# The expert tile's TensorE order: gate, last tile's turn, next rows, last tile's down, up, with separate signals for gate and up weights

### What is the reference?

```python
# D_MODEL = 1024, D_EXPERT = 256, N_EXPERTS = 32, two experts per token
for e in range(N_EXPERTS):
    he = jax.nn.silu(hf @ w_gate[e]) * (hf @ w_up[e])
    out = out + combine[:, e:e + 1] * (he @ w_down[e])
```

### What does the change do?

The block of gate and up is parted. TensorE's tile is now: gate of tile t, turn of tile t-1's product, turn of tile t+1's rows, down of tile t-1, up of tile t. Gate and up of a tile share one PSUM bank, and tiles alternate between banks 2 and 3; the turned product goes back into its own tile's bank. Gate and up weights have a semaphore each per buffer, and buffers are released by `gate_done` and `up_done` apart. SyncE issues a tile's gate loads first and then its up loads. The silu can run as soon as gate is done, and VectorE's order follows TensorE's.

```diff
--- before.py
+++ after.py
...
@@ -484,13 +485,15 @@
 
             sp.wait_ge(hist_ps, 2)
 
-            def load_gu(r, e):
-                b, h = r // 2, r % 2
-                sp.dma_start(WG[b][h].rearrange("p k n -> p (k n)"), w_gate[e].rearrange("o p n -> (o p) n")).then_inc(gu_full[r], 16)
-                sp.dma_start(WU[b][h].rearrange("p k n -> p (k n)"), w_up[e].rearrange("o p n -> (o p) n")).then_inc(gu_full[r], 16)
+            def load_g(r, e):
+                sp.dma_start(WG[r // 2][r % 2].rearrange("p k n -> p (k n)"), w_gate[e].rearrange("o p n -> (o p) n")).then_inc(wg_full[r], 16)
+
+            def load_u(r, e):
+                sp.dma_start(WU[r // 2][r % 2].rearrange("p k n -> p (k n)"), w_up[e].rearrange("o p n -> (o p) n")).then_inc(wu_full[r], 16)
 
             def load_first(n):
-                load_gu(n, slice(n, n + 1))
+                load_g(n, slice(n, n + 1))
+                load_u(n, slice(n, n + 1))
                 sp.dma_start(WD[n // 2][n % 2], w_down[n:n + 1].rearrange("o p k n -> (o p) k n")).then_inc(wd_full[n], 16)
 
             load_first(0)
@@ -500,17 +503,18 @@
             load_first(2)
             load_first(3)
 
-            def load_owned(at, r):
+            def owned_by_place(at):
                 at = slice(at, at + 1) if isinstance(at, int) else ds(at, 1)
-                e = sp.value_load(owner[0:1, at], min_val=0, max_val=NE - 1)
-                load_gu(r, ds(e, 1))
+                return ds(sp.value_load(owner[0:1, at], min_val=0, max_val=NE - 1), 1)
 
             def over(i, t, b):
-                sp.wait_ge(gu_done, cnt(i, t, 1, -2))
+                sp.wait_ge(up_done, cnt(i, t, 1, -2))
                 sp.sem_inc(loads_begun)
                 for h in range(2):
                     at = 2 * (t - 1) + h
-                    load_owned(at if i is None else i * 2 + at, later(t)[0] + h)
+                    e = owned_by_place(at if i is None else i * 2 + at)
+                    load_g(later(t)[0] + h, e)
+                    load_u(later(t)[0] + h, e)
 
             sp.wait_ge(routed, 1)
             for p in range(2):
@@ -518,9 +522,14 @@
             for s in range(2):
                 sp.dma_start(g2b[s], mod_vec(5, P, s)).then_inc(g2_in, 16)
             sp.wait_ge(owned, 1)
-            for n in range(4, LOADS):
-                sp.wait_ge(gu_done, last_use[n - 4])
-                load_owned(unit_of(n), n % 4)
+            for t in range(1, ALWAYS + 1):
+                new = [(n, owned_by_place(unit_of(n))) for n in in_tile[t] if n >= 4 and unit_of(n) // 2 == t - 1]
+                for n, e in new:
+                    sp.wait_ge(gate_done, last_use[n - 4])
+                    load_g(n % 4, e)
+                for n, e in new:
+                    sp.wait_ge(up_done, last_use[n - 4])
+                    load_u(n % 4, e)
 
             sp.dma_start(gfb, a["g_final"].rearrange("(o n) -> o n", o=1).to_broadcast([P, D])).then_inc(fin_in, 16)
             for s, rows in ((0, P), (1, NSAMPLE)):
@@ -851,24 +860,30 @@
                     pe.wait_ge(full_of[r0 + h], cnt(i, t, per // 2, per // 2 * more))
                 return [r0, r0 + 1]
 
-            def gate_up(i, t, b):
-
-                slots = weights(i, t, gu_full, 32)
+            def hidden(b, slots, buf, n):
+                rows = SLOTS // len(slots)
+                for k in range(KT):
+                    for h, r in enumerate(slots):
+                        last = pe.matmul(PS[h * rows:(h + 1) * rows, 2 + b, n * DE:(n + 1) * DE],
+                                         hG[:, b, k * SLOTS + h * rows:k * SLOTS + (h + 1) * rows], buf[r // 2][r % 2][:, k, :],
+                                         start=(k == 0), stop=(k == KT - 1))
+                return last
+
+            def gate_half(i, t, b):
+                slots = weights(i, t, wg_full, 16)
                 pe.wait_ge(hg_ready, cnt(i, t, 2))
-                rows = SLOTS // len(slots)
-                for n, buf in enumerate((WG, WU)):
-                    for k in range(KT):
-                        for h, r in enumerate(slots):
-                            last = pe.matmul(PS[h * rows:(h + 1) * rows, 2, n * DE:(n + 1) * DE],
-                                             hG[:, b, k * SLOTS + h * rows:k * SLOTS + (h + 1) * rows], buf[r // 2][r % 2][:, k, :],
-                                             start=(k == 0), stop=(k == KT - 1))
-                last.then_inc(gu_done, 1)
-
-            def turn_hidden(i, t):
+                hidden(b, slots, WG, 0).then_inc(gate_done, 1)
+
+            def up_half(i, t, b):
+                slots = weights(i, t, wu_full, 16)
+                pe.wait_ge(sil_ready, cnt(i, t))
+                hidden(b, slots, WU, 1).then_inc(up_done, 1)
+
+            def turn_hidden(i, t, b):
                 pe.wait_ge(he_ready, cnt(i, t))
                 pe.sem_inc(turns_begun)
                 for k in range(2):
-                    last = pe.transpose(PS[:, 3, k * SLOTS:(k + 1) * SLOTS], he[:, k * P:(k + 1) * P], ident[:, :])
+                    last = pe.transpose(PS[:, 2 + b, k * SLOTS:(k + 1) * SLOTS], he[:, k * P:(k + 1) * P], ident[:, :])
                 last.then_inc(he_ps, 1)
 
             def down(i, t, b):
@@ -884,20 +899,23 @@
                 last.then_inc(down_done, 1)
 
             def expert_tile(i, t, b):
-                gate_up(i, t, b)
+                gate_half(i, t, b)
+                turn_hidden(i, t - 1, 1 - b)
                 turn_rows(i, t + 1, 1 - b)
                 down(i, t - 1, 1 - b)
-                turn_hidden(i, t)
+                up_half(i, t, b)
 
             def expert_tiles(first, last):
                 turn_rows(None, first, slot(first))
-                gate_up(None, first, slot(first))
+                gate_half(None, first, slot(first))
                 turn_rows(None, first + 1, slot(first + 1))
-                turn_hidden(None, first)
+                up_half(None, first, slot(first))
                 tiles(pe, first + 1, last - 1, expert_tile, ALWAYS - 2 if first == 1 else 0)
-                gate_up(None, last, slot(last))
+                gate_half(None, last, slot(last))
+                turn_hidden(None, last - 1, slot(last - 1))
                 down(None, last - 1, slot(last - 1))
-                turn_hidden(None, last)
+                up_half(None, last, slot(last))
+                turn_hidden(None, last, slot(last))
                 down(None, last, slot(last))
 
             pe.wait_ge(routed, 1)
@@ -1124,9 +1142,11 @@
                 act.wait_ge(t_ps, cnt(i, t))
                 act.activation(hG[:, b, 0:512], PS[:, 0, :], ACT.Copy).then_inc(hg_ready, 1)
 
-            def swish_gate(i, t):
-                act.wait_ge(gu_done, cnt(i, t))
-                act.activation(sil, PS[:, 2, 0:DE], ACT.Silu).then_inc(sil_ready, 1)
+            def swish_gate(i, t, b):
+                act.wait_ge(gate_done, cnt(i, t))
+                if t >= 2:
+                    act.wait_ge(he_ready, cnt(i, t, 1, -1))
+                act.activation(sil, PS[:, 2 + b, 0:DE], ACT.Silu).then_inc(sil_ready, 1)
 
             def scale_g2(i, t, b):
 
...
@@ -1590,13 +1610,14 @@
                 dve.wait_ge(t_ps, cnt(i, t))
                 dve.tensor_copy(hG[:, b, 512:1024], PS[:, 1, :]).then_inc(hg_ready, 1)
 
-            def gate_hidden(i, t):
+            def gate_hidden(i, t, b):
                 dve.wait_ge(sil_ready, cnt(i, t))
-                dve.tensor_tensor(he, PS[:, 2, DE:2 * DE], sil, ALU.mult).then_inc(he_ready, 1)
-
-            def take_hidden(i, t):
+                dve.wait_ge(up_done, cnt(i, t))
+                dve.tensor_tensor(he, PS[:, 2 + b, DE:2 * DE], sil, ALU.mult).then_inc(he_ready, 1)
+
+            def take_hidden(i, t, b):
                 dve.wait_ge(he_ps, cnt(i, t))
-                dve.tensor_copy(heT.rearrange("p k s -> p (k s)"), PS[:, 3, 0:2 * SLOTS]).then_inc(het_ready, 1)
+                dve.tensor_copy(heT.rearrange("p k s -> p (k s)"), PS[:, 2 + b, 0:2 * SLOTS]).then_inc(het_ready, 1)
 
             def select_g2(i, t, b):
                 dve.wait_ge(g2_scaled, cnt(i, t))
@@ -1611,23 +1632,23 @@
                 dve.tensor_tensor(Y[:, b, :], PS[:, 4 + 2 * b:6 + 2 * b, :].rearrange("p h n -> p (h n)"), gsel[b], ALU.mult).then_inc(y_dve, 1)
 
             def expert_tile(i, t, b):
-                gate_hidden(i, t)
+                take_hidden(i, t - 1, 1 - b)
                 take_rows(i, t + 1, 1 - b)
                 weigh(i, t - 1, 1 - b)
-                take_hidden(i, t)
+                gate_hidden(i, t, b)
                 select_g2(i, t, b)
 
             def expert_tiles(first, last, peeled):
                 take_rows(None, first, slot(first))
-                gate_hidden(None, first)
                 take_rows(None, first + 1, slot(first + 1))
-                take_hidden(None, first)
+                gate_hidden(None, first, slot(first))
                 select_g2(None, first, slot(first))
```

(16 more changed lines are left out.)

### What does the profiler show before the change?

One profiled execution on the slowest core, in us unless ns is written; L12 is line 12 of the kernel. 1 busy time (PEld: TensorE's weight loads), 2 busy tenths in 40 slices (PEclk: granted clock), 3 DMA queues, 4 the chain that ended last, 5 costly groups with the idle time before them and its releaser, 6 DMA issues. The chain is left out here.

```text
span 939.1 us, 12130 instructions
## 1 busy us (share of the span) xinstructions
PE 837.4 (89%) x4994; PEld 610.1 (65%) x4994; DVE 504.8 (54%) x754; ACT 191.3 (20%) x286; POOL 156.5 (17%) x152
## 2 busy tenths in 40 slices
PE   2899999999999999899999999628999988797776
PEld 1588887345999999798777544625666655454432
DVE  1427999999999735703755344661333331312236
ACT  4211121101225213821200022101111111111003
POOL 1000000000033345342322000011222221211110
PEclk9899999999999999999999999558999989989899
DMA  9932232211223313459899580614999999999926
GB/s 320 304 95 79 56 89 90 90 45 45 79 62 96 96 46 90 123 193 309 300 329 331 205 350 24 277 61 171 414 406 416 414 417 378 391 388 411 381 76 249
DMA packets 112600, 204.16 MB, mean 217 GB/s; under 512 B 9484, under 2 KB 68212, under 8 KB 104350
## 3 DMA queue, kind: packets, MB, share of 16 engines
q1 hardware_dynamic: 94192, 159.36, 47.8%
q10 hardware_dynamic: 12830, 34.93, 9.6%
q0 software_dynamic: 5520, 9.06, 2.6%
HBM read 199.49 MB, written 14.84 MB: 228 GB/s over the span
## 5 line engine op out<-in xcount | busy, mean ns | idle before, releaser
L862 PE MATMUL PS<-arena 128*64 128x256 f32 (+1 forms) x1056 | 148.6, 411 | 31.6 <-issue 26.5
L1295 DVE SCALAR_TENSOR_TENSOR arena<-arena,VT 128x574 f32<-128x574 f32 x240 | 175.2, 817 | 0.0
L862 PEld LDWEIGHTS PS<-arena 128*64 128x64 f32 (+1 forms) x1056 | 107.3, 157 | 68.1 <-issue 41.9
L1699 POOL TENSOR_TENSOR wL<-arena,wH 128x1024 fp32r<-128x1024 f32 x32 | 82.6, 2604 | 373.1 <-ACT wH L1002 373.1
L552 PE MATMUL PS<-arena 128*128 128x272 f32 x512 | 120.6, 399 | 1.6 <-DVE arena L1257 1.6
L552 PEld LDWEIGHTS PS<-arena 128*128 128x128 f32 x512 | 99.2, 194 | 22.6 <-issue 1.6
L1595 DVE TENSOR_TENSOR arena<-PS,arena 128x256 f32<-128x256 f32 x19 | 8.1, 425 | 141.5 <-ACT arena L1129 141.5
L619 PE MATMUL PS<-gH,wH 128*128 128x272 f32 x384 | 80.2, 290 | 1.9 <-DVE wL L1277 1.2
L619 PE MATMUL PS<-gH,wL 128*128 128x272 f32 x384 | 79.8, 289 | 0.0
L619 PE MATMUL PS<-gL,wH 128*128 128x272 f32 x384 | 79.7, 289 | 0.0
L882 PE MATMUL PS<-arena 128*64 128x512 f32 (+1 forms) x264 | 69.1, 597 | 1.4 <-DVE arena L1599 1.4
(11 more groups left out here) (276 smaller groups left out, 978.4 us busy)
## 6 DMA issues: line engine op xcount, KB each, us to landing
arena<-w_gate SPq DMA_DIRECT2D x32, 1024.0 KB, 11.2
arena<-w_up SPq DMA_DIRECT2D x32, 1024.0 KB, 16.7
arena<-w_down ACTq DMA_DIRECT2D x28, 1024.0 KB, 15.2
arena<-w_ada SPq DMA_DIRECT2D x12, 2048.0 KB, 10.4
arena<-w_in SPq DMA_DIRECT2D x40, 512.0 KB, 5.2
arena<-w_ada_f SPq DMA_DIRECT2D x4, 2048.0 KB, 8.9
arena<-x_prompt SPq DMA_DIRECT2D x8, 512.0 KB, 8.2
arena<-w_in SPq DMA_DIRECT2D x4, 1024.0 KB, 6.4
```

Of the source, the lines that this page charges most:

```text
L862: last = pe.matmul(PS[h * rows:(h + 1) * rows, 2, n * DE:(n + 1) * DE], hG[:, b, k * SLOTS + h * rows:k * SLOTS + (h + 1) * rows], buf[r / ...
L1295: dve.scalar_tensor_tensor(out=total, in0=src, scalar=tap, in1=total, op0=ALU.mult, op1=ALU.add).then_inc(conv_step, 1)
L1699: pool.tensor_tensor(wL2[q % 2][:, m], WP[q % 2][:, m], wH2[q % 2][:, m], ALU.subtract).then_inc(gw_split, 1)
```

### How fast was the old version?

| | before |
|---|---|
| measured time | 937.46 us (935.69 to 938.75) |
| profiled execution, own time / span | 940.93 / 939.1 us |
| PE, DVE, ACT, POOL busy | 89%, 54%, 20%, 17% |
| mean granted TensorE clock | 0.949 |
| L862, gate and up matmuls: busy / idle before | 148.6 / 31.6 us |
| L882, down matmuls: busy / idle before | 69.1 / 1.4 us |
| L1129, silu: busy / idle before | 7.3 / 210.2 us |
| HBM read / written | 199.49 / 14.84 MB |

### Faster or slower?

Change in run time: -0.39%.

The changed kernel takes 935.08 us (median of 20 runs, 931.59 to 939.64), the kernel before on the same chip 939.0 us (935.16 to 943.84). The ratio is 0.9961, 95% interval 0.9949 to 0.9974: about 3.9 us faster, half of the 8 us forecast from the first time of before, 937.46.

A forecast was written before the change was run, and what follows sets the result against it. The prediction took the DMA engines to bound most of the expert stage. Gains of 2.5 us (head), 3 us (idleness) and 7.5 us (tail), partly taken back, were put at 8 us: 929.5 us, range 924 to 935.

The forecast's parts named there:

- The DMA engines set the pace, not TensorE: In most of the expert stage, weight transfers rather than matmuls limit the time; the bytes do not change.
- Head and idleness: Expert stage: first gate load leaves after half the first block, 2.5 us; earlier gate-buffer release fills most of 3 us DMA dips.
- The tail: Stage end: work after the last up weights arrive falls from 18.5 to about 11 us, 7.5 us less.
- The 5 us taken back at the end: Stage end: the last down pass waits for down weights landing about 893.5 us less 5 us, and gains overlap; 8 us remain.
- The gains of 13 us: Expert stage, before the cut to 8 us: 2.5 us at its start, 3 us of DMA dips, 7.5 us at its end.
- Where TensorE is full the new order adds no wait: Full stretches of the expert stage: each product and copy hides under a half block or a row turn; no added wait.
- the first two terms: Expert stage: 2.5 us from the earlier first gate load and 3 us of DMA dips, most of it filled.
- The way to a slower end: Two short waits per tile drop the clock; last up half and down at 1.2 GHz, about 941 us; slower: chance 0.05.

The follow-up runs named there:

- the second set of the change: The changed kernel run again without edit, beside the kernel before on the same chip: 936.03 us (12 runs) against 938.05, ratio 0.9974.

### Why was the prediction half right?

**The main cause.** The expert stage is set by the stream of expert weights, and the change is faster because less of TensorE's work is left once the last up weights have landed. In the profiles it fell from 18.6 to 11.3 us, because the last tile's gate half and part of the down of the tile ahead of it are done by then. The last up weights themselves came no sooner: 250.05 us after the stage's first gate half, against 249.43 before. 7.3 us less 0.6 is the 6.7 us by which the profiled stage got shorter, and the medians show 3.9 us of it (939.0 to 935.08). A part of the possible gain is held back by the order in which SyncE issues the loads: it issues a tile's gate loads and then its up loads in one queue, so a load whose buffer is free can stand behind a wait for one that is not. With the loads issued in the order in which buffers come free the kernel took 931.68 us, 4.35 us under the changed kernel on the same chip (936.03) and 0.72% under the kernel before (938.05).

**"The DMA engines set the pace, not TensorE": right.** With 22 MB fewer down weights and all of TensorE's work left in, the time was 902.17 us, and TensorE's waits for gate and up weights, 23.0 us in the change, were gone.

**Head and idleness, 2.5 + 3 us by which the last up weights were to be in sooner: this step failed.** As DMA work both terms came. The first gate load left 5.4 us after the first gate half began, in place of 10.9; 12 us into the stage 1.6 MB more had been moved than before (4 us at 400 GB/s), and after 240 us 2.4 MB more (6 us, where 5.5 were forecast). The dip from 792 to 804 us was filled (DMA share 0.87 to 1.00), less a new one from 672 to 684 us (1.01 to 0.95). But the last up weights landed 0.6 us later, not 5.5 us sooner. The prediction took every byte moved sooner as a gain for the last up weights. The new order also ran the down of tile 17 sooner, so that the last tile's down loads left at 870.55 us in place of 882.57, and with them most of their 2 MB now went ahead of the last up weights: behind the landing of these 0.9 MB were moved, against 2.6 MB before. This is read from the bytes of the profiles (the second profile of the change has the same figures); no run held the down loads back, so how much sooner the up weights would then land is not shown.

The prediction also gave each load the moment at which its own buffer comes free, and did not follow the one queue that issues them. The second gate load, whose buffer came free together with the first one's, waited behind an up load until 647.24 us, and a later up load left 16.2 us after its buffer was free. With the loads issued as buffers come free the last up weights landed 1.5 us sooner with the new order on TensorE (248.6 against 250.05 us) and 3.2 us sooner with the old one (248.3 against 251.5). Even that is only 0.8 to 1.2 us sooner than the 249.43 us of before.

**The tail, 18.5 to about 11 us after the last up weights: right, in part by luck.** It is 11.3 us. The prediction took the gate half and tile 18's down as done before the weights arrive, and then 4.8 us for the up half, which is half of a block at a lower granted clock. The up half took 3.65 us, but it had to wait 1.8 us for tile 18's down, because the last gate half began only at 878.30 us, when its own weights were in. From there on 19.3 us of work ran with waits only for copies, so in the change it is the last gate weights that TensorE waits for last. With the loads issued as buffers come free that gate half ran sooner and faster, the up half began 0.2 us after its weights had landed, and 9.7 us stood behind them.

That the new order matters is shown by its absence: with signals and loads apart, the loads issued as buffers come free, and the old order on TensorE, the kernel took 936.58 us against 938.52 for before, by the ratios 3.8 us more than the same loads with the new order, and 14.4 us stood behind the landing of the last up weights. The order alone does not do it: with a tile's gate and up loads waited for together, and both released after the up half, the kernel took 951.65 us, 13.6 us more than before. The prediction left out that an up buffer now comes free later within a tile, since two turns and a down stand ahead of the up half.

**The 5 us taken back at the end: this did not come.** The gains of 13 us were cut to 8, because the last down weights were to land about 893.5 us less 5 us, read from the 46% of DMA share between 888 and 900 us before the change, and to hold up the last down pass. In the kernel before they landed at 898.11 us, since the transfers thin out, and in the change at 890.87. The last down pass began at 893.90 us, and its only wait was 1.12 us for VectorE's copy. "Where TensorE is full the new order adds no wait" held: after its first gate half the stage has, beside the waits for weights, 2.4 us of waits, all in its last tile. So the 6.7 us of the profiled stage are near the 8 us forecast by luck: the 5.5 us of the first two terms did not arrive, and neither did the 5 us that were taken back.

**The size.** The measured 935.08 us lies 0.08 us over the range of 924 to 935, and 5.6 us over the 929.5 forecast; 1.5 us of that is the kernel before, which took 939.0 us in these runs. Both profiles of the change give a stage 6.7 us shorter than the one profile of before. The medians give 3.9 us (20 runs) and 2.0 us (12 runs). The profiled execution of before was 1.9 us slower than its median, and both of the change were 2 to 3 us faster than theirs. Of the unprofiled runs only time and mean clock are known: among the second set of the change, the fastest was 929.34 us at 0.958 and the slowest 938.01 at 0.950. Where in the stage a typical execution of the change loses those 2 to 3 us stays open. That the load order costs about 4 us rests on timed runs; its division in the stage into up weights that land later (1.5 us) and a last gate half that starts late and runs slowly (1.6 us) rests on one profile each.

**The way to a slower end.** More and shorter waits per tile were to lower the clock and leave the last up half at 1.2 GHz. It did not come there: the last up half and the last down took 3.65 us each at a granted clock of 1.00 (2.4 GHz). The gate half ahead of them, after a wait of 5.03 us, did run slowly (5.30 us, granted clock 0.86 from 876 to 888 us), but so did the block before the change (9.64 us, 0.84 from 888 to 900 us).

### What carries over to other kernels?

When buffers are released one by one, follow the issuing queue too: write the loads in the order in which their buffers come free, or a free buffer waits behind a busy one. Where a stream of loads sets a stage, count two terms apart: when the last needed bytes have landed, and how much work stands behind them; and read the landing itself, since the start of the work that uses the bytes can be later. Bytes moved sooner help only if they are the ones waited for: a reorder that lets other loads leave sooner puts them ahead in the same stream. A reorder can also hold buffers longer; with joint waits and a joint release it cost 13.6 us here.

### What did the runs show of the hardware that was not expected?

- The last gate half took 5.30 us after a wait of 5.03 us in the change, and 3.67 us after a wait of 2.17 us with the loads issued as buffers come free. The granted clock of the stretch from 876 to 888 us was 0.86 in the first case and 1.00 in the second. A late load so costs more than its lateness. The Trainium skill, "TensorE: Matmul & The Clock Gate", section "HAM oscillation", describes waits for loads after which the next work starts at the lower clock; these rows agree.
- A 1 MB gate load took 17.9 us from issue to landing (median) in the change and 11.2 us before, with the same bytes in all. The last one left at 852.8 us in place of 864.6 and landed at 878.2 in place of 877.5. The DMA rate did not fall: the stretches from 708 to 768 us moved 417 to 423 GB/s in the change and 412 to 419 before. The loads left sooner and shared the same engines with more others; that this alone is the reason is a reading. The Trainium skill, "DMA: Bandwidth & Descriptors", section "Issuing engines are not separate DMA queues", says that DMAs of all issuing engines run on the same 16 DMA engines and interleave, which agrees. A longer time to landing was no sign of harm here.
